# Gate and up of two feed-forward stages by seven block products in place of eight

## The diff under test

Panels 1 to 10 of the second and third stage (panel 0 stays) are computed by a scheme of Strassen and Winograd. Features are halved into two groups of four blocks (`half`), columns into two tiles of 128 (`row`), tokens into two parts of 128 (`part`). For gate and for up (`q`), seven products of four matmuls with 128 columns replace four tiles' worth of eight half-width products. GpSimd makes the sums and differences of weight blocks: four operations of 128x1024 for a panel, into two alternating buffers and, for one, in place. VectorE makes the token differences once a stage and combines the products (`add`) between the steps of the adaLN sum, which are now interleaved one by one. ScalarE copies the first half of product `a` out of PSUM and takes silu. The loops of these stages are unrolled. The diff, cut to its core:

```diff
+        blk_s = [[work(16128 + 3072 * j + 1024 * i, 4, 2, P) for i in range(3)] for j in range(2)]
+        blk_acc = work(22272, 2, T2)
+        class Blocks:
...
+            def tokens(self, half, part):
+                return hT[:, 4 * half:4 * half + 4, part * self.n:part * self.n + self.n]
+            def bank(self, p, i):
+                return PS[(6, 7, 0, 1, 2, 3)[(5 * p + i) % 6]][:, 0:self.n]
...
+        def weights_of(w, row, half, pair):
+            return w[:, 4 * half:4 * half + 4, 256 * pair + P * row:256 * pair + P * row + P]
+        def paired(w, row, half):
+            return w[:, 4 * half:4 * half + 4, :].rearrange("p k (q r n) -> p k q r n", q=2, r=2)[:, :, :, row, :]
...
 # TensorE
+                if blk:
+                    chunk()
+                    ada_sum(nconds, blk_acc)
+                    for i in range(1, 11):
+                        block_products(blk, i)
+                        ada_sum(nconds, blk_acc)
+                    pe.wait_ge(s["blk_taken"], blk.made(11))
...
+            def block_products(blk, i):
+                w = panel(8, 512)
+                sums = blk_s[i % 2]
+                made, two, summed = blk.made(i), blk.two(i), blk.sums(i)
+                def product(bank, a, b, more=False):
+                    for k in range(4):
...
+                for q in range(2):
+                    p = 2 * (i - 1) + q
+                    a, b, cc, e, d = (blk.bank(p, j) for j in range(5))
+                    done = made + 5 * q
+                    ps = lambda n: sums[n][:, :, q, :]
...
+                    product(a, weights_of(w, 0, 0, q), blk.tokens(0, 0)).then_inc(s["blk_act"], 1)
+                    pe.wait_ge(s["blk_sums"], summed + 2)
...
+                    product(b, ps(1), blk.t2).then_inc(s["blk_ready"], 1)
+                    if p:
+                        pe.wait_ge(s["blk_taken"], made - 6 if q == 0 else made + 1)
+                    product(cc, ps(0), blk.t1).then_inc(s["blk_ready"], 1)
+                    pe.wait_ge(s["blk_sums"], summed + 3)
...
+                    product(e, weights_of(w, 1, 0, q), blk.t3).then_inc(s["blk_ready"], 1)
+                    pe.wait_ge(s["blk_copied"], two + q + 1)
+                    product(a, weights_of(w, 0, 1, q), blk.tokens(1, 0), more=True).then_inc(s["blk_ready" if q else "blk_act"], 1)
+                    pe.wait_ge(s["blk_sums"], summed + 4)
+                    if p:
+                        pe.wait_ge(s["blk_taken"], made - 1 if q == 0 else made + 5)
+                    product(d, ps(2), blk.tokens(1, 1)).then_inc(s["blk_ready"], 1)
+                    pe.wait_ge(s["blk_taken"], done + 3)
+                    product(e, weights_of(w, 1, 1, q), blk.t4, more=True).then_inc(s["blk_ready"], 1)
...
 # VectorE
+            def ada_steps(cond, nconds, acc, first, end):
...
+            def ffn_blocks(blk, par, bias, cond, norm_of):
...
+                for i in range(1, 11):
+                    ada(bias, 1 - par, i - 1, nconds)
...
+                    ada_steps(cond, nconds, blk_acc, 0, 1)
+                    step, two, out, gate = 1, blk.two(i), blk.out(i), blk.gate
+                    for q in range(2):
...
+                        add(blk.v, b, blk.m1)
+                        ada_steps(cond, nconds, blk_acc, step, step + 1)
+                        add(blk.w, cc, blk.v)
+                        ada_steps(cond, nconds, blk_acc, step + 1, step + 2)
+                        add(o[:, 3 * n:4 * n], e, blk.w)
+                        ada_steps(cond, nconds, blk_acc, step + 2, step + 3)
+                        if q:
+                            dve.wait_ge(s["blk_silu"], two + 1)
+                            add(o[:, 0:n], a, gate[:, 0:n], op=ALU.mult)
+                        add(o[:, n:2 * n], d, blk.w)
+                        add(o[:, 2 * n:3 * n], e, blk.v)
+                        if q:
+                            dve.wait_ge(s["blk_silu"], two + 2)
+                            add(o[:, n:4 * n], o[:, n:4 * n], gate[:, n:4 * n], product=False, op=ALU.mult)
+                        else:
+                            ada_steps(cond, nconds, blk_acc, step + 3, step + 4)
+                        step += 4
...
 # GpSimd
+            def sum_blocks(blk, scaled):
...
+                for i in range(1, 11):
+                    m = blk.first + 2 * i
+                    w = slot(m % NSLOT, 8, 512)
+                    sums, summed = blk_s[i % 2], blk.sums(i)
+                    pool.wait_ge(panel_loaded[m % NSLOT], (m // NSLOT + 1) * 32)
+                    if i > 2:
+                        pool.wait_ge(s["panel_used"], m - 3)
+                    G.tensor_tensor(sums[0], paired(w, 1, 0), paired(w, 1, 1), ALU.add).then_inc(s["blk_sums"], 1)
+                    pool.wait_ge(s["blk_sums"], summed + 1)
+                    G.tensor_tensor(sums[1], sums[0], paired(w, 0, 0), ALU.subtract).then_inc(s["blk_sums"], 1)
+                    pool.wait_ge(s["blk_sums"], summed + 2)
+                    G.tensor_tensor(paired(w, 1, 0), paired(w, 0, 0), paired(w, 1, 0), ALU.subtract).then_inc(s["blk_sums"], 1)
+                    G.tensor_tensor(sums[2], paired(w, 0, 1), sums[1], ALU.subtract).then_inc(s["blk_sums"], 1)
```

More of the change, by code:

```diff
@@ L28 @@
 NEG = -1e30
+FFN_FIRST = (23, 59, 97)
+FFN_BLOCKS = (1, 2)
 CONST, _at = {}, 0
@@ L214, in build @@
             "tok_turned", "tok_copied", "sum_cleared",
+            "blk_tokens", "blk_sums", "blk_act", "blk_copied", "blk_ready", "blk_taken", "blk_silu",
             "final_copied",
@@ L343, in build, with __init__, out, sums @@
         silu_t = work(11264, 2, T2)
+        blk_s = [[work(16128 + 3072 * j + 1024 * i, 4, 2, P) for i in range(3)] for j in range(2)]
+        blk_acc = work(22272, 2, T2)
+        class Blocks:
+            def __init__(self, stage):
+                self.width = T2 if stage == 0 else L
+                self.n = n = self.width // 2
+                self.nconds = 2 if stage == 0 else 1
+                self.at = FFN_BLOCKS.index(stage)
+                self.first = FFN_FIRST[stage]
+                self.act = work(0, KF, self.width)
+                self.gate = work(11264, 4 * n)
+                self.m1, self.v, self.w = (work(12288 + L * i, n) for i in range(3))
+                self.t1, self.t2, self.t4 = (work(13056 + 4 * L * i, 4, n) for i in range(3))
+                self.t3 = self.tokens(0, 1)
+            def tokens(self, half, part):
+                return hT[:, 4 * half:4 * half + 4, part * self.n:part * self.n + self.n]
+            def bank(self, p, i):
+                return PS[(6, 7, 0, 1, 2, 3)[(5 * p + i) % 6]][:, 0:self.n]
+            def out(self, i):
+                return self.act[:, 2 * i:2 * i + 2, :].rearrange("p a b -> p (a b)")
+            def sums(self, i):
+                return 40 * self.at + 4 * (i - 1)
+            def made(self, i):
+                return 120 * self.at + 12 * (i - 1)
+            def two(self, i):
+                return 20 * self.at + 2 * (i - 1)
+        def weights_of(w, row, half, pair):
+            return w[:, 4 * half:4 * half + 4, 256 * pair + P * row:256 * pair + P * row + P]
+        def paired(w, row, half):
+            return w[:, 4 * half:4 * half + 4, :].rearrange("p k (q r n) -> p k q r n", q=2, r=2)[:, :, :, row, :]
         e_act = work(0, KE, L)
@@ L395, in ffn @@
             def ffn(w_in, w_out, ada):
+                assert panels.n in FFN_FIRST, panels.n
                 with turns(sp, 5, panels=(panels, 4)) as i:
@@ L642, in project_tok, with ffn @@
                 last.then_inc(s["proj_ready"], 1)
-            def ffn(width, nconds):
+            def ffn(width, nconds, blk=None):
+                act_v = blk.act if blk else act_t
                 await_h(2 if width == T2 else 1)
@@ L661, in chunk @@
                         last.then_inc(s["gu_ready"], 1)
[L663 to L669, removed]
+                if blk:
[6 more added lines that the diff above has]
+                else:
+                    with turns(pe, 5, panels=(c["panels"], 4), ada=(c["ada"], 2), acc=(c["acc"], 2), gu=(c["gu"], 4 // nb)):
+                        for _ in range(2):
+                            chunk()
+                            ada_sum(nconds)
+                    chunk()
+                    ada_sum(nconds)
+                    pe.wait_ge(s["gu_taken"], c["gu"].n + 2)
                 for m in range(8):
@@ L673, in ffn @@
                     for k in range(KF):
-                        last = mm(bank[:, 0:width], w[:, k, :], act_t[:, k, 0:width], k == 0, k == KF - 1)
+                        last = mm(bank[:, 0:width], w[:, k, :], act_v[:, k, 0:width], k == 0, k == KF - 1)
                     last.then_inc(s["out_ready"], 1)
                     if m == 0:
-                        ada_sum(nconds)
+                        ada_sum(nconds, blk_acc if blk else acc_t)
+            def block_products(blk, i):
[4 more added lines that the diff above has]
+                    for k in range(4):
```

(142 more changed lines are left out.)

## The computation

```python
def swiglu_ffn(h, w_gate_up, w_down):
    gt, up = jnp.split(h @ w_gate_up, 2, axis=-1)
    return (jax.nn.silu(gt) * up) @ w_down
...
mod = cond @ ada_w[i] + ada_b[i]
sh1, sc1, g1, sh2, sc2, g2 = [m[:, None, :] for m in jnp.split(mod, N_MOD, axis=-1)]
```

## Baseline

| what | value |
|---|---|
| time, median of 3 runs (lowest to highest) | 2527.35 us (2525.67 to 2528.68) |
| the profiled execution's own time | 2529.28 us |
| its span | 2527.5 us |
| busy: TensorE matmul, weight load | 2366.8 us (94%), 1555.6 us (62%) |
| busy: VectorE, ScalarE, GpSimd | 979.8 us (39%), 412.7 us (16%), 71.1 us (3%) |
| chain that ended last: TensorE, VectorE | 87%, 8% |
| 1530 to 1600 us (third feed-forward stage): TensorE, VectorE, GpSimd busy | 70.00, 36.01, 0.00 us of 70 |
| the same stretch: granted TensorE clock, DMA share | 0.96, 0.74 |

### Profiler output for the unedited kernel

How to read it: one execution, slowest core, us unless ns; L and a number is a source line. 1 busy time by engine, 2 the same in 40 slices (tenths; PEclk the granted TensorE clock), 3 DMA queues, 4 the chain that set the end, 5 groups by cost and what they waited for, 6 DMA issues and landing times.

```text
span 2527.5 us, 38131 instructions
## 1 busy us (share of the span) xinstructions
PE 2366.8 (94%) x16480; PEld 1555.6 (62%) x16480; DVE 979.8 (39%) x1906; ACT 412.7 (16%) x961; POOL 71.1 (3%) x91
## 2 busy tenths in 40 slices
PE   6999999899999989799999889999988789999997
PEld 4444453344444446478887567888765677777775
DVE  3585463544453025945421654540434420000002
ACT  2311340100000011520001031000422221110101
POOL 0210210000000000000000000000012000000000
PEclk9999999999999999899999999999997989999999
DMA  8443432243454222038884215885531148888883
GB/s 308 150 144 134 138 97 67 94 139 133 144 168 116 87 106 69 1 100 290 300 222 139 100 56 190 299 268 169 175 134 36 67 155 297 310 305 308 309 309 130
DMA packets 305659, 427.29 MB, mean 169 GB/s; under 512 B 11539, under 2 KB 166706, under 8 KB 305258
## 3 DMA queue, kind: packets, MB, share of 16 engines
q1 hardware_dynamic: 301456, 419.79, 49.3%
q10 hardware_dynamic: 4058, 5.35, 0.7%
HBM read 423.88 MB, written 1.13 MB: 168 GB/s over the span
## 4 chain that ended last, share of the span: by engine, by line
PE 87%; DVE 8%; DMA 2%; ACT 1%; issue 1%; ACTq 0%; POOL 0%; SPq 0%; DVEq 0%; POOLq 0%
PE banks L508 76%; DVE mem L1427 2%; PE banks L517 1%; PE banks L1246 1%; ACT mem L2237 1%; DVE mem L1424 1%; PE banks L743 1%; DMA mem<-in_moe_w_gate_up 1%; DVE mem L1420 1%; PE banks L1095 1%; DVE mem L1775 1%; PE banks L778 1%; DVE mem L1829 1%; PE banks L581 1%; DVE mem L1472 1%
## 5 line engine op out<-in xcount | busy, mean ns | idle before, releaser
L508 PE MATMUL banks<-mem 128*32 128x128 f32 (+5 forms) x12752 | 1995.7, 369 | 55.5 <-ACT mem L2237 36.4
L508 PEld LDWEIGHTS banks<-mem 128*32 128x32 f32 (+3 forms) x12752 | 1302.1, 148 | 740.3 <-issue 545.0
L1424 DVE SCALAR_TENSOR_TENSOR mem<-mem 128x512 f32<-128x512 f32 (+5 forms) x596 | 383.2, 676 | 21.7 <-ACT mem L2237 9.9
L1427 DVE TENSOR_TENSOR mem<-mem,banks 128x256 f32<-128x256 f32 (+2 forms) x108 | 56.0, 518 | 756.7 <-ACT mem L2237 727.8
L2237 ACT ACTIVATE mem<-banks 128x512 f32<-128x512 f32 (+5 forms) x318 | 127.3, 427 | 1154.9 <-PE banks L508 925.5
L2237 ACT ACTIVATE mem<-mem 128x256 f32<-128x256 f32 (+7 forms) x431 | 185.5, 481 | 761.0 <-DVE mem L1424 533.8
L1424 DVE SCALAR_TENSOR_TENSOR mem<-banks,mem 128x256 f32<-128x256 f32 (+7 forms) x258 | 133.6, 543 | 434.6 <-PE banks L508 345.9
L517 PE MATMUL banks<-mem 128*128 128x128 f32 (+5 forms) x408 | 67.6, 304 | 39.6 <-DMA mem<-in_gdn_conv_w 12.5
L1427 DVE TENSOR_TENSOR mem<-mem 128x256 f32<-128x256 f32 (+12 forms) x221 | 79.1, 366 | 36.4 <-ACT mem L2237 23.7
L517 PEld LDWEIGHTS banks<-mem 128*128 128x128 f32 (+5 forms) x408 | 50.9, 157 | 65.6 <-issue 20.7
L1427 DVE TENSOR_TENSOR mem<-banks,mem 128x256 f32<-128x256 f32 (+4 forms) x104 | 43.2, 417 | 74.7 <-PE banks L508 43.9
(11 more groups left out here) (168 smaller groups left out, 722.7 us busy)
## 6 DMA issues: line engine op xcount, KB each, us to landing
mem<-in_ada_w SPq DMA_DIRECT2D x96, 1024.0 KB, 9.8
mem<-in_moe_w_gate_up SPq DMA_DIRECT2D x64, 1024.0 KB, 10.4
mem<-in_ffn_w_in SPq DMA_DIRECT2D x44, 1024.0 KB, 6.9
mem<-in_moe_w_down SPq DMA_DIRECT2D x48, 768.0 KB, 5.1
mem<-in_moe_w_gate_up SPq DMA_DIRECT2D x32, 768.0 KB, 9.4
mem<-in_ffn_w_out SPq DMA_DIRECT2D x32, 704.0 KB, 6.8
mem<-in_ffn_w_gate_up SPq DMA_DIRECT2D x22, 1024.0 KB, 6.4
mem<-in_ab_w_in SPq DMA_DIRECT2D x16, 1024.0 KB, 6.9
```

The costliest lines, as they stand in the source:

```text
L508: ins = nc.tensor.matmul(o, lhsT, rhs, start=start, stop=stop)
L1424: return V.scalar_tensor_tensor(out=o, in0=a, scalar=sc, in1=b, op0=op0, op1=op1)
L1427: return V.tensor_tensor(o, a, b, op)
```

## Forecast, written ahead of the run

VectorE and GpSimd taking turns were to bound 20 panels: 9.6 + 5.5 + 0.5 + 0.5 = 16.1 us each, about 2 us more than before, 40 us in all, giving 2567 us, range 2517 to 2602.

## Measured

New time over old: 1.0395, so slower.

The changed kernel takes 2628.44 us (median of 4 runs, 2623.1 to 2631.6) where the kernel before takes 2528.01 us beside it: a ratio of 1.0395, 95% interval 1.0376 to 1.0415. It is slower by 100 us. The span of its profiled run is 2629.7 us, against 2527.5 us before.

What follows compares the result with a forecast made beforehand.

Steps and rivals of the forecast that it cites:

- The engines take turns: Block panels: GpSimd's additions (9.6 us a panel) and VectorE's seven two-SBUF-operand additions (5.5 us) exclude each other.
- The prediction's next link: In each block, VectorE's late block additions hold back TensorE's last product; part of about 2 us more a panel.
- 16 to 17 us a panel: Each of 20 panels: 9.6 + 5.5 us plus 0.5 us first step and 0.5 us product, 16.1 us.
- The gain on TensorE: Block panels: 112 passes at 0.119 us plus 0.7 us adaLN sums, 14.0 us; at best 0.4 us gained, some 7 in all.
- The rival: Additions do not exclude each other; TensorE alone sets 14.0 us a panel, 2519 us; no own chance (faster 0.20, same 0.08).

## Looking back

### Why the prediction was right on the cause and wrong on the size

The main cause of the measured outcome: GpSimd's weight sums and VectorE's operations on two SBUF operands exclude each other, and VectorE's held-up operations stand in the chain that TensorE waits for. Moving one operand of VectorE's running adaLN sum into PSUM, with GpSimd's work left as it was, took the kernel from 2628.4 to 2545.4 us.

- **The engines take turns.** The prediction read this from one small stretch before, in which a VectorE scan and two GpSimd operations held each other up (it calls both additions; the first is a multiplication), and carried it to the multiply-adds. That was right: beside GpSimd each took 2.6 us, ending 0.5 us after a GpSimd addition ended, and 0.74 us with one operand in PSUM. The Trainium skill (SBUF — State Buffer, "SBUF: two separate sides") says that of a VectorE operation with two SBUF inputs and a GpSimd operation that reads SBUF, the one that starts first holds the shared port for its whole instruction. By that rule, the trace agrees. The prediction's next link held too: TensorE's last product in a block waited for the block addition behind the held-up multiply-adds, 2.64 us in the panel shown.
- **16 to 17 us a panel: the step that failed.** The prediction took the time of a panel as the sum of what the two engines have to do (9.6 us of GpSimd's operations, 6.5 us of VectorE's adaLN steps and product), as if one of the two were always at work. The panels took 18.5 us on average, and 83 us of the 100 came from them where 40 were forecast. What the sum leaves out is that GpSimd stands still. The ring has four slots; GpSimd's next gate and up panel is asked for only when a block's products and VectorE's last multiply-add are done, and GpSimd then waits until the panel has landed. In the changed kernel's third stage its four additions ran from 1615.83 to 1626.46, 10.6 us with the turns; then came 7.5 us of waiting: 18.1 us from one start to the next (1633.95). In those 10.6 us VectorE gets one multiply-add done per GpSimd addition, with the block additions queued behind, so the block can't end before GpSimd is nearly through, and the next panel can't be asked for before the block ends. The sum of busy times was too low here, because the period was set by a loop of release, load, sums and blocks.
- **TensorE's clock was left out.** Over the ten panels of the second stage the granted clock was 1.00 before and 0.89 in the changed kernel, that is, part of the time at 1.2 in place of 2.4 GHz. TensorE had waited between its products: 35.5 of 184.4 us idle, against 0.7 us with GpSimd's additions cut to 32 elements, where the clock was 1.00. The same 1197 records were busy for 148.9 us in the changed kernel and 130.1 us there. So of the 53.6 us between these two stretches 34.8 are idle time and 18.8 are longer busy time. Waits without a lower clock cost little of the latter: with the running sum in PSUM TensorE was idle 9.7 us at a clock of 1.00, and busy 132.5 us. That it is the longer waits that bring the clock down is read from these runs together; no run changed the waits alone. Two products of the changed kernel show the slower passes, first one at the end of a 3.68 us wait, then one in a panel beside which GpSimd is idle (eight weight loads each); below them both stretches with the granted clock, 0.53 and 1.00 (the third number from the end):

```profile
1774.26 1.70 PEld L751 LDWEIGHTS banks<-mem 128*128 128x128 f32 x8 [3.68 <-DVE mem L1539]
...
1782.77 0.97 PEld L751 LDWEIGHTS banks<-mem 128*128 128x128 f32 x8
...
1774.26:1775.96 1.70, 1.70 (x8) 1.69 (x8) 1.70 (x1) 0.00 (x0) 1.70 (x1) 0.53 0.00 0
1782.77:1783.74 0.97, 0.97 (x11) 0.97 (x10) 0.97 (x3) 0.00 (x0) 0.00 (x0) 1.00 1.20 295
```

- **The norms were left out.** In the changed kernel GpSimd starts its first sums at the first of the eight scalings of the norm ahead of the stage, which read two SBUF operands as well, and the eight took 11.6 us in place of 3.3. That is 17 of the 100 us over two stages.
- **The gain on TensorE was set too low.** The prediction gave the seven products 14.0 us a panel, from passes of 0.119 us. With GpSimd's additions cut to 32 elements a panel took 13.08 us: about 0.11 us a pass (8 passes in 0.89 us), and the waits between the products cost nothing when nobody is late. The change did have 1.27 us a panel to win, 25 us in all. With the weight sums at full length it lost 100 us.
- **The rival** (no exclusion, TensorE alone sets the time, 2519 us) had the mechanism wrong. Its time is 11 us above an estimate of the kernel without the exclusion: with GpSimd's additions cut to 32 elements the expert stage began 20 us earlier than in the kernel before, which would be 2508 us.

### What to carry to other kernels

An idle engine is not free help: before moving elementwise work to GpSimd, list VectorE's operations that read two SBUF operands in the same stretch, and those from SBUF to SBUF with one (the next section has one that was held up), and ask which engine waits for what stands behind them in VectorE's order. A sum of the busy times of two engines that take turns can be too low, as here (16.1 us against 18.5); follow one buffer through its loop of release, load and use to find the period. Where the two must run side by side, put one operand of VectorE's operations in PSUM: here that made each of them 0.74 us again.

### What the runs showed of the hardware that was not expected

Even the smallest operation waits out the rest of GpSimd's. With the running sum in PSUM, VectorE's addition of 128x4 elements in the adaLN columns reads two SBUF operands, and takes 1.68 us beside a GpSimd addition where it takes 0.16 us alone; the addition of 128x128 with one operand in PSUM just ahead of it takes 0.28 us. From the timeline of that kernel:

```profile
1220.10 2.67 POOL L2953 TENSOR_TENSOR mem<-mem 128x1024 f32<-128x1024 f32 x1
...
1220.48 0.28 DVE L1539 TENSOR_TENSOR mem<-banks,mem 128x128 f32<-128x128 f32 x1
...
1221.11 1.68 DVE L1539 TENSOR_TENSOR mem<-mem 128x4 f32<-128x4 f32 x1
```

An operation with one SBUF operand can be held up too. With GpSimd's later start, the first step of the adaLN sum beside the norm, a scaling from SBUF to SBUF, ended 0.29 us after a GpSimd addition ended and took 2.58 us, where it takes 0.48 us alone:

```profile
1128.94 2.80 POOL L2951 TENSOR_TENSOR mem<-mem 128x1024 f32<-128x1024 f32 x1
...
1129.45 2.58 DVE L1573 TENSOR_SCALAR mem<-mem 128x512 f32<-128x512 f32 x1
```

GpSimd pays too, but less: in the block panels 2.35 us for most of its first additions, ahead of which VectorE has no such operation under way, and 2.67 to 2.81 us for the others, each begun while VectorE was at work on two SBUF operands. With the running sum in PSUM the second and third took 2.35 us too.
